# Expert results stored by token and choice with an indirect DMA, in an eight-core encoder layer

## The chip, the cores and the metric

The kernel runs on the 8 NeuronCores of one Trainium2 chip, one program on all of them, each core with its own half of one batch element's tokens (2048 tokens). The time is the device time in microseconds of the slowest core. Names: PE is TensorE (PEld its weight loads), DVE is VectorE, ACT is ScalarE, POOL is GpSimd, SP is SyncE, which here only issues DMAs. q0 is the DMA queue that POOL issues to, q1 the one of SP.

## What is computed

One encoder layer: RMSNorm and a projection, two groups of attention heads, an output projection with a residual, then a mixture of experts with a residual, then a final RMSNorm. The change is in the mixture of experts:

```
g_w, g_idx = top_k(softmax(h @ wg_r + bg_r), 1)
top_v, top_i = top_k(expert logits of that group, 2)
weights = g_w * softmax(top_v)
for e in range(16):
    a = silu(h @ w_gate[e]) * (h @ w_up[e])
    y = y + combine[:, e] * (a @ w_down[e])
x = rmsnorm(x + y)
```

So each token has two experts out of 16, a first and a second choice. A core has 2048 tokens and so 4096 pairs of token and choice.

## The kernel before

Attention and the output projection fill the first 1100 us. While the output projection runs (the block that begins at L985), the router's logits are made tile by tile (128 tokens are a tile), `choose` picks the two experts of each token, and `rank` and `place` count how many tokens each expert has before a given one. `order_experts` sorts the experts by their number of tokens. `tell` builds with matmuls a table that says which token sits in which slot: `who` (L1156) carries the token's row inside its tile and the tile's number, `where` the slot. `room_left` checks that every expert fits its room and works out `moved_by`, the distance by which an expert's rows move when the experts are sorted. The last step, L1224, writes `ids`: for each slot the number of its token.

The expert at place r in the sorted order gets a fixed room of ROOM[r] slots: 512, 448, 448, 384, 384, 352, 320, 320, 288, 288, 288, 256, 256, 256, 224, 224, in all 5248 slots in 46 tiles of up to 128 slots. An expert's tokens fill its room from the front. 4096 slots hold a token. The other 1152 have `ids` 0 and are handled as though they held token 0. If an expert overflows its room the whole core takes a dense path, which does not run here.

The sparse path: for each expert r PE turns the token rows (`turn_x`, L1558), makes gate and up products in four steps (`gate_up`), of which the first, `gate_up(r + 1, 0)`, stands ahead of the down products of expert r, then the down products of each tile (L155, in PSUM banks 4 to 6). DVE (L1537) and ACT (L1500) copy half a row each from PSUM to one of four buffers `ysb`; SP stores a buffer to `ys_scratch` in DRAM as soon as both halves are there (L1450), and the copy of tile t waits until the store of tile t - 4 has landed. All fetches are POOL's, in this order written out by hand (`sparse_pool`): the token rows of expert r (`token_rows`, L950, an indirect DMA by `ids`; tile t waits until tile t - 4 is turned), its gate and up weights (`weight_rows`, L943, 1 MB each, an indirect DMA by expert; they wait until the gate and up products of expert r - 2 are done, since weights have two buffers), and its down weights (these wait for the last down product of expert r - 2).

After the last expert POOL waits until every store has landed and fetches the results back, by token: for each tile of 128 tokens and each choice an indirect DMA by `pos` of 128 rows of 4 KB (L1483, 32 of them, into 12 buffers of 512 KB that were the weights' buffers). DVE adds each, times its weight, to x2 (L1545), ACT sums the squares (L1394), DVE scales (L1404), and SP stores the tile to `out` (L1410).

The lines that the change touches in the expert stage and the tail:

```
e.dma_start(out=ys_d[row:row + m, :], in_=ysb[t % 4][0:m, :]).then_inc(ys_out[t % 4], 16)          # L1450, SP
e.indirect_dma_start(out=ygl[i % NY], out_offset=None, in_=ys_d[:, :],
                     in_offset=bass.IndirectOffsetOnAxis(ap=pos[:, i % 2, i // 2:i // 2 + 1], axis=0),
                     bounds_check=bcreg, oob_is_err=False).then_inc(yg_in[i % NY], 16)              # L1483, POOL
```

## Time and profile before

| | |
|---|---|
| median of 3 runs | 1508.91 us (1508.84 to 1508.94) |
| the profiled execution | 1506.86 us |
| its span, core 7, the slowest | 1504.9 us |
| spans of the eight cores | 1489.5 to 1504.9 us |
| PE / DVE / ACT / POOL busy in the span | 80% / 48% / 52% / 22% |
| DMA, mean over the span | 137 GB/s |

The profile is of the slowest core of one execution. The stretches that matter below are, in us from the span's start: the end of routing (1097 to 1117), the expert stage (1128 to 1412) and the tail (1412 to 1505).

### The profile page before, as it was taken

How to read it: one execution, taken by the hardware profiler on the slowest of the kernel's cores; microseconds unless marked ns; L12 is line 12 of the kernel's file. 1: busy time of each engine (PE TensorE's matmuls, PEld its weight loads, DVE VectorE, ACT ScalarE, POOL GpSimd, SP SyncE). 2: the span in 40 equal slices, each digit the busy share in tenths (PEclk: the TensorE clock that was granted, in tenths of full speed). 3: DMA queues.
4: the chain of work that ended last, by engine and by line, in shares of the span. 5: the costliest groups of instructions: out<-in, count | busy, mean ns of one | idle time of the engine just before them, and what ended most of it. 6: DMA issues, size and time to landing. Idle time of an engine off the chain costs nothing. (4 is left out here: it accounts for less than half of the span.)

```text
span 1504.9 us, 32057 instructions; the slowest of 8 cores (1489.5 to 1504.9 us)
## 1 busy us (share of the span) xinstructions
PE 1200.5 (80%) x11394; PEld 707.5 (47%) x11394; DVE 715.1 (48%) x1597; ACT 786.7 (52%) x1068; POOL 335.1 (22%) x410
## 2 busy tenths in 40 slices
PE   0899998999999799997887888699728999897300
PEld 0344444666656544444444444366524555565200
DVE  1566661656555641116474646146533333332277
ACT  1244446999989722128999999544302222221122
POOL 0233332111111101111111111011113333332270
PEclk9999998999999989997989989899858999999755
DMA  8433312777767625656777667533127899999597
GB/s 176 118 126 113 87 55 43 87 93 93 84 81 92 71 44 70 68 72 85 87 84 86 85 84 86 122 128 99 64 84 218 292 295 321 297 305 296 188 313 279
DMA packets 74990, 205.89 MB, mean 137 GB/s; under 512 B 11024, under 2 KB 18192, under 8 KB 68688
## 3 DMA queue, kind: packets, MB, share of 16 engines
q0 software_dynamic: 51104, 136.62, 50.0%
q1 hardware_dynamic: 23728, 67.17, 13.2%
q8 instruction: 99, 1.62, 0.5%
q14 instruction: 59, 0.48, 0.1%
HBM read 228.41 MB, written 84.41 MB: 208 GB/s over the span
## 5 line engine op out<-in xcount | busy, mean ns | idle before, releaser
L209 PE MATMUL pair<-s_QT,s_KT 64*128 64x256 bf16 (+1 forms) x2304 | 234.5, 280 | 51.5 <-ACT s_PTf L190 41.3
L190 ACT ACTIVATE s_PTf<-pair 128x1024 bf16<-128x1024 f32 (+1 forms) x288 | 263.6, 1036 | 10.2 <-PE pair L209 8.8
L190 ACT ACTIVATE s_PT<-pair 128x1024 bf16<-128x1024 f32 (+1 forms) x288 | 262.0, 1030 | 11.0 <-PE pair L209 10.5
L659 PE MATMUL bank<-s_V,s_PT 128*128 128x129 bf16 x2240 | 179.7, 224 | 8.4 <-DVE s_PT L200 5.9
L659 PEld LDWEIGHTS bank<-s_V,s_PT 128*128 128x128 bf16 x2240 | 129.7, 99 | 68.6 <-issue 68.0
L209 PEld LDWEIGHTS pair<-s_QT,s_KT 64*128 64x128 bf16 x2304 | 80.4, 95 | 114.2 <-issue 83.4
L895 PE MATMUL bank<-s_Vp,s_PTf 128*128 128x65 bf16 x2240 | 126.5, 201 | 8.4 <-DVE s_PTf L200 6.6
L895 PEld LDWEIGHTS bank<-s_Vp,s_PTf 128*128 128x128 bf16 x2240 | 91.1, 101 | 74.2 <-issue 73.7
L155 PE MATMUL bank<-s_Otok,s_hT 128*128 128x512 bf16 x512 | 120.8, 380 | 0.0
L1358 ACT ACTIVATE s_sg<-pair 128x288 f32<-128x288 f32 (+7 forms) x64 | 28.4, 444 | 137.2 <-PE pair L155 137.2
L1363 DVE TENSOR_TENSOR s_aT<-s_sg,pair 128x288 bf16<-128x288 f32 (+7 forms) x64 | 31.7, 496 | 131.0 <-PE pair L155 131.0
L848 DVE TENSOR_TENSOR s_Vp<-s_V,s_eb 128x780 bf16<-128x780 bf16 (+7 forms) x32 | 87.4, 2731 | 11.2 <-PEq L697 6.0
L200 DVE TENSOR_TENSOR s_PTf<-s_PTf,s_maskf 128x768 bf16<-128x768 bf16 x64 | 39.1, 623 | 101.0 <-ACT s_PTf L190 97.3
L155 PE MATMUL bank<-s_wdb,s_aT 128*128 128x512 bf16 (+3 forms) x368 | 84.9, 386 | 1.0 <-DVE s_aT L1363 1.0
L166 POOL DMA_DIRECT2D wg_scratch<-wg x64 | 33.1, 517 | 206.1 <-ACT s_PT L190 93.5
L155 PEld LDWEIGHTS bank<-s_Otok,s_hT 128*128 128x128 bf16 x512 | 50.3, 98 | 60.8 <-issue 1.1
L166 POOL DMA_DIRECT2D wu_scratch<-wu x64 | 33.1, 518 | 202.7 <-ACT s_PTf L190 88.0
L200 DVE TENSOR_TENSOR s_PT<-s_PT,s_eb 128x768 bf16<-128x768 bf16 x64 | 39.2, 624 | 80.0 <-ACT s_PT L190 79.3
L166 POOL DMA_DIRECT2D wd_scratch<-wd x64 | 33.2, 518 | 191.6 <-ACT s_PTf L190 78.5
L757 DVE CAST s_KT<-pair 128x512 bf16<-128x512 f32 x32 | 21.8, 690 | 106.8 <-PE pair L155 106.8
L716 ACT ACTIVATE s_V<-bank 128x512 bf16<-128x512 f32 x32 | 19.2, 600 | 98.4 <-PE bank L155 98.4
L155 PE MATMUL pair<-s_hT,s_wKf 128*128 128x512 bf16 x256 | 62.6, 391 | 8.6 <-PEq L558 8.6
(218 smaller groups left out, 1875.3 us busy)
## 6 DMA issues: line engine op xcount, KB each, us to landing
ys_scratch<-s_ysb SPq DMA_DIRECT2D x36, 512.0 KB, 10.2
s_Otok<-xb SPq DMA_DIRECT2D x32, 512.0 KB, 4.0
wg_scratch<-wg POOLq DMA_DIRECT2D x64, 256.0 KB, 5.3
wu_scratch<-wu POOLq DMA_DIRECT2D x64, 256.0 KB, 5.3
wd_scratch<-wd POOLq DMA_DIRECT2D x64, 256.0 KB, 5.7
s_xc<-xb SPq DMA_DIRECT2D x16, 512.0 KB, 3.6
out<-s_xgT SPq DMA_DIRECT2D x16, 512.0 KB, 8.8
hm_scratch<-s_hmb SPq DMA_DIRECT2D x16, 256.0 KB, 2.1
```

What stands on the lines that cost most here:

```text
L155: last = e.matmul(out=out_ap, lhsT=l, rhs=r, start=(k == 0), stop=(k == n - 1))
L166: e.dma_start(out=dst[ex * 128:(ex + 1) * 128, cols], in_=w[ex][:, cols]).then_inc(turned16[ex], 16)
L190: e.activation(out=PT[:, g % RING, :].rearrange("p (z n) -> p z n", z=2)[:, :, 0:n], in_=pairs[g % 2][:, :].rearrange("p (z n) -> p z n", ...
L200: e.tensor_tensor(out=v, in0=v, in1=mk.unsqueeze(1).broadcast_to([128, 2, n]), op=ALU.min).then_inc(s["masked"], 1)
L209: mm = e.matmul(out=banks[2 * (g % 2) + z][:, k * 256:(k + 1) * 256 - q0], lhsT=KT[64 * z:64 * z + 64, st["d"], kb * 128:(kb + 1) * 128], ...
L659: mm = e.matmul(out=banks[4 + 2 * (u % 2) + z][:, q * 129:(q + 1) * 129], lhsT=PT[:, g % RING, at0:at0 + 128], rhs=V[:, st["kb"] + k, st[" ...
L716: e.activation(out=V[:, n, :, :].rearrange("p d (z w) -> p (d z) w", z=2)[:, :, 0:64], in_=bk.rearrange("p (h w) -> p h w", h=8), func=AF. ...
L757: e.tensor_copy(out=KT[:, d, blk * 512:(blk + 1) * 512], in_=banks[k % 4]).then_inc(k_kept, 1)
L848: e.tensor_tensor(out=Vp[u % 2][:, 0:nk, :].rearrange("p n (z w) -> p n z w", z=2), in0=V[:, 0:nk, d, :].rearrange("p n (z w) -> p n z w", ...
L895: mm = e.matmul(out=banks[4 + u % 4][:, o0:o0 + 65], lhsT=PT[:, g % RING, at0:at0 + 128], rhs=Vp[u % 2][:, st["kb"] + k, z * 65:(z + 1) * 65],
L1358: e.activation(out=sg[gq % 2][:, 0:n], in_=banks[0 if gq % 2 == 0 else 2][:, 0:n], func=AF.Silu).then_inc(s["silued"], 1)
L1363: e.tensor_tensor(out=aT[b2][:, ft, 0:n], in0=sg[gq % 2][:, 0:n], in1=banks[1 if gq % 2 == 0 else 3][:, 0:n], op=ALU.mult).then_inc(s["act ...
```

## The change

Results are stored by POOL with an indirect DMA, each row at 2 * token + choice of a `ys_scratch` of 4096 rows, so that the two results of a token lie side by side. `who` now carries 2p + 1 or 2p + 2 (p the token's row in its tile) and the tile's number is weighed with 256, so that a slot's table entry is 1 + 2 * token + choice, and 0 where the slot is empty. From it come `yid`, the row to store to, and `ids`, `yid` shifted right by one. An empty slot gets 1e6 added and is out of bounds in both, so neither its fetch nor its store is done. Since rows of `xg` that are not fetched are still turned and multiplied, four buffers are zeroed once at the start. The tail reads 256 rows, 1 MB, for a tile of 128 tokens, with a plain DMA of 8 KB for each partition, also issued by POOL. `moved_by` and `pos` are gone.

```diff
-            e.tensor_scalar(out=who[:, :, 0:64], in0=hit[:], scalar1=pcol, scalar2=None, op0=ALU.mult)
+            for c in range(2):
+                e.tensor_scalar(out=who[:, 4 * c:4 * c + 4, 0:64], in0=hit[:, 4 * c:4 * c + 4, :], scalar1=who_of[c],
+                                scalar2=None, op0=ALU.mult)
...
-                            for per_rho, out in ((room_of, over), (row_of, moved_by)):
-                                step(e.tensor_tensor(out=scr[:], in0=byrho[:], in1=per_rho.unsqueeze(2).broadcast_to([128, 16, 16]), op=ALU.mult))
-                                step(e.tensor_reduce(out=out[:], in_=scr[:].rearrange("p r e -> p e r"), axis=AX.X, op=ALU.add))
+                            step(e.tensor_tensor(out=scr[:], in0=byrho[:], in1=room_of.unsqueeze(2).broadcast_to([128, 16, 16]), op=ALU.mult))
+                            step(e.tensor_reduce(out=over[:], in_=scr[:].rearrange("p r e -> p e r"), axis=AX.X, op=ALU.add))
...
-                            step(e.tensor_tensor(out=moved_by[:], in0=moved_by[:], in1=ebase[:, 0, :], op=ALU.subtract))
+                        for i in range(4):
+                            e.memset(xg[i][:], 0.0)
...
-                        e.tensor_copy(out=ids[:], in_=banks[2][:, 64:64 + NT]).then_inc(ids_ok, 1)
+                        found = banks[2][:, 64:64 + NT]
+                        step(e.tensor_scalar(out=empty[:], in0=found, scalar1=0.0, scalar2=1.0e6, op0=ALU.is_equal, op1=ALU.mult))
+                        step(e.scalar_tensor_tensor(out=yid[:], in0=found, scalar=-1.0, in1=empty[:], op0=ALU.add, op1=ALU.add))
+                        e.tensor_scalar(out=ids[:], in0=yid[:], scalar1=1, scalar2=None, op0=ALU.logical_shift_right).then_inc(ids_ok, 1)
...
-                    for t in range(NT):
-                        r, j, m = slot_tile(t)
-                        row = ROW[r] + 128 * j
-                        e.wait_ge(sp["y_v"], t + 1)
-                        e.wait_ge(sp["y_a"], t + 1)
-                        e.dma_start(out=ys_d[row:row + m, :], in_=ysb[t % 4][0:m, :]).then_inc(ys_out[t % 4], 16)
...
+                    def results(r):
+                        for t in range(FIRST[r], FIRST[r + 1]):
+                            m = slot_tile(t)[2]
+                            e.wait_ge(sp["y_v"], t + 1)
+                            e.wait_ge(sp["y_a"], t + 1)
+                            e.indirect_dma_start(out=ys_d[:, :], out_offset=bass.IndirectOffsetOnAxis(ap=yid[0:m, t:t + 1], axis=0),
+                                                 in_=ysb[t % 4][0:m, :], in_offset=None,
+                                                 bounds_check=bcreg_y, oob_is_err=False).then_inc(ys_out[t % 4], 16)
...
                         weights(r)
                         down_weights(r)
+                        if r >= 2:
+                            results(r - 2)
+                    results(NEXP - 2)
+                    results(NEXP - 1)
...
-                    e.wait_ge(pos_ok, 1)
-                    for i in range(32):
-                        if i >= NY:
-                            e.wait_ge(yg_used, i - NY + 1)
-                        e.indirect_dma_start(out=ygl[i % NY], out_offset=None, in_=ys_d[:, :],
-                                             in_offset=bass.IndirectOffsetOnAxis(ap=pos[:, i % 2, i // 2:i // 2 + 1], axis=0),
-                                             bounds_check=bcreg, oob_is_err=False).then_inc(yg_in[i % NY], 16)
+                    for tk in range(16):
+                        if tk >= NY:
+                            e.wait_ge(yg_used, 2 * (tk - NY + 1))
+                        e.dma_start(out=ygl[tk % NY], in_=ys_d[256 * tk:256 * (tk + 1), :].rearrange("(p c) n -> p (c n)", c=2)).then_inc(yg_in[tk % NY], 16)
```

POOL's instructions in the loop over the experts, from the down weights at place 7 to the weights at place 8, before (s_xg are token rows, s_wg and s_wgb gate weights, s_wu and s_wub up weights, s_wdb down weights):

```order
L943 DMA s_wdb<-wd_scratch,s_widx 128x4096
L950 DMA s_xg<-hm_scratch,s_ids 128x1024 x2
L950 DMA s_xg<-hm_scratch,s_ids 32x1024
L943 DMA s_wg<-wg_scratch,s_widx 128x4096
L943 DMA s_wu<-wu_scratch,s_widx 128x4096
```

and of the change, at the same place:

```order
L942 DMA s_wdb<-wd_scratch,s_widx 128x4096
L1464 DMA ys_scratch<-s_ysb,s_yid 4096x1024 x3
L949 DMA s_xg<-hm_scratch,s_ids 128x1024 x2
L949 DMA s_xg<-hm_scratch,s_ids 32x1024
L942 DMA s_wg<-wg_scratch,s_widx 128x4096
L942 DMA s_wu<-wu_scratch,s_widx 128x4096
```

The stores of expert r - 2 now stand in POOL's stream, behind the down weights of expert r and ahead of the token rows of expert r + 1, and go through q0 in that order.

DVE at the end of routing, before:

```order
L1188 TENSOR_TENSOR s_ct_scr<-s_ct_byrho,s_ct_rk 128x256
L1189 TENSOR_REDUCE s_moved_by<-s_ct_scr 128x16
L1190 TENSOR_TENSOR s_ct_over<-s_ct_count,s_ct_over 128x16
L1191 TENSOR_REDUCE s_ct_cmax<-s_ct_over 128x1
L1192 TENSOR_SCALAR s_ovf<-s_ct_cmax 128x1
L1193 TENSOR_TENSOR s_moved_by<-s_moved_by,s_ebase 128x16
L1165 CAST s_ct_table<-pair 128x128
L1224 CAST s_ids<-pair 128x46
```

and of the change:

```order
L1193 TENSOR_TENSOR s_ct_over<-s_ct_count,s_ct_over 128x16
L1194 TENSOR_REDUCE s_ct_cmax<-s_ct_over 128x1
L1195 TENSOR_SCALAR s_ovf<-s_ct_cmax 128x1
L1169 CAST s_ct_table<-pair 128x128
L1229 TENSOR_SCALAR s_ct_empty<-pair 128x46
L1230 SCALAR_TENSOR_TENSOR s_yid<-pair,s_ct_empty 128x46
L1231 TENSOR_SCALAR s_ids<-s_yid 128x46
```

Three steps on `moved_by` are gone from ahead of the table's copy, and two steps are added behind the last matmul.

## Rows read from the trace of the kernel before

**Rows 1.** The page, DMA share in tenths in 40 equal slices of the span.

```profile
DMA  8433312777767625656777667533127899999597
```

**Rows 2.** PE by stretches: length, busy (instructions), granted clock, DMA share, GB/s.

```profile
1141.00:1200.00 59.00, 56.88 (x348) 1.00 0.82 262
1200.00:1240.00 40.00, 40.00 (x254) 1.00 0.97 298
1240.00:1395.00 155.00, 136.06 (x1019) 0.96 0.99 306
```

**Rows 3.** Waits of PE, 1128 to 1413: us in total, times, longest.

```profile
PE pair L155 <- DMA s_wub<-wu_scratch,s_widx: 12.2, 4, 5.2
PE pair L155 <- DMA s_wu<-wu_scratch,s_widx: 6.3, 2, 3.8
PE bank L1558 <- DMA s_xg<-hm_scratch,s_ids: 1.1, 1, 1.1
```

**Rows 4.** DMA, 1240 to 1395: queues (packets, MB, share of 16 engines), and one issue group.

```profile
q0 software_dynamic: 5708, 35.16, 79.0%
q1 hardware_dynamic: 3355, 12.04, 19.2%
...
s_xg<-hm_scratch,s_ids POOLq DMA_INDIRECT x22, 12.1
```

**Rows 5.** One short stretch, all engines: PE, PEld, DVE, ACT, POOL, clock, DMA share, GB/s.

```profile
1190.00:1195.00 5.00, 5.00 (x40) 3.03 (x38) 2.24 (x4) 0.54 (x1) 2.02 (x2) 1.00 1.04 421
```

**Rows 6.** DVE at the end of routing: start, us, instruction.

```profile
1112.34 0.42 DVE L1188 TENSOR_TENSOR s_ct_scr<-s_ct_byrho,s_ct_rk 128x256 f32<-128x256 f32 x1
...
1113.90 0.17 DVE L1190 TENSOR_TENSOR s_ct_over<-s_ct_count,s_ct_over 128x16 f32<-128x16 f32 x1
1114.18 0.17 DVE L1191 TENSOR_REDUCE s_ct_cmax<-s_ct_over 128x1 f32<-128x16 f32 x1
...
1114.71 0.18 DVE L1193 TENSOR_TENSOR s_moved_by<-s_moved_by,s_ebase 128x16 f32<-128x16 f32 x1
1115.06 0.29 DVE L1165 CAST s_ct_table<-pair 128x128 bf16<-128x128 f32 x1 [0.17 <-DVE s_moved_by L1193]
```

**Rows 7.** DVE: a memset earlier in the program, and the first addition of the output projection.

```profile
L734 DVE MEMSET s_V<- 128x256 bf16 x1 | 0.3, 272 | 1.4 <-PEq L558 1.4
...
969.93 0.69 DVE L1199 TENSOR_TENSOR s_x<-pair,s_xc 128x512 f32<-128x512 f32 x1 [13.33 <-PE pair L155]
```

**Rows 8.** POOL and PE around the down products at place 10.

```profile
1326.85 1.00 POOL L943 DMA_INDIRECT s_wdb<-wd_scratch,s_widx  x1 [10.56 <-PE bank L1558]
1328.12 1.01 POOL L950 DMA_INDIRECT s_xg<-hm_scratch,s_ids  x1 [0.28 <-issue]
...
1334.55 5.45 PE L155 MATMUL bank<-s_wdb,s_aT 128*128 128x512 bf16 x24
```

**Rows 9.** The stores by SP in the whole stage: ns min/median/max of an issue, and landing.

```profile
L1450 SPq DMA_DIRECT2D ys_scratch<-s_ysb x46: 317/320/506, 1160.4 to 1412.5; - x46
...
DMA to landing us min/median/max: 2.6/9.8/16.2
```

**Rows 10.** The tail's first fetch on POOL and first addition on DVE.

```profile
1417.35 1.00 POOL L1483 DMA_INDIRECT s_wg<-ys_scratch,s_pos  x1 [30.01 <-DMA ys_scratch<-s_ysb]
...
1422.89 1.28 DVE L1545 SCALAR_TENSOR_TENSOR s_x<-s_wg,s_w,s_x 128x1024 f32<-128x1024 f32 x1 [11.16 <-DMA s_wg<-ys_scratch,s_pos]
```

**Rows 11.** The tail: queues in 1418 to 1500, and DVE near the end.

```profile
q0 software_dynamic: 4608, 16.78, 68.3%
q1 hardware_dynamic: 2047, 7.46, 22.2%
...
1490.53 2.67 DVE L1545 SCALAR_TENSOR_TENSOR s_x<-s_wu,s_w,s_x 128x1024 f32<-128x1024 f32 x2
...
1494.65 2.66 DVE L1545 SCALAR_TENSOR_TENSOR s_x<-s_wub,s_w,s_x 128x1024 f32<-128x1024 f32 x2
...
1499.34 1.28 DVE L1404 SCALAR_TENSOR_TENSOR s_xgT<-s_x,s_ssc,s_aT 128x1024 f32<-128x1024 f32 x1 [0.17 <-DVE s_ssc L1400]
```

More of the change, by code:

```diff
@@ L115, in build @@
     iota_d = din("iota", [128, 128], BF16)
-    rk_d = din("rk", [128, 354])
+    rk_d = din("rk", [128, 356])
     hm_d = nc.dram_tensor("hm_scratch", [2048, 1024], BF16).ap()
@@ L138, in build @@
         bcreg = es.enter_context(nc.gpsimd.register("bcreg"))
+        bcreg_y = es.enter_context(nc.gpsimd.register("bcreg_y"))
         br_sp = es.enter_context(nc.sync.register("br_sync"))
@@ L912, in build @@
             posall = sb(pc, "posall", [128, 2, 16], F32)
-            pos = sb(pc, "pos", [128, 2, 16], I32)
             ids = sb(pc, "ids", [128, NT], I32)
+            yid = sb(pc, "yid", [128, NT], I32)
             widx = sb(pc, "widx", [128, 16], I32)
-            moved_by = sb(pc, "moved_by", [128, 16], F32)
             comb = sb(pc, "comb", [128, 16, 16], F32)
@@ L991, in build @@
                 iota = ct("iota", [128, 128], BF16)
-                rk = ct("rk", [128, 354])
+                rk = ct("rk", [128, 356])
+                who_of = [rk[:, 354:355], rk[:, 355:356]]
+                empty = ct("empty", [128, NT])
                 pcol, weigh2, tkc = rk[:, 0:1], rk[:, 1:2], rk[:, 2:18]
@@ L1086, in _ @@
                         e.reg_mov(bcreg, 2047)
+                        e.reg_mov(bcreg_y, 4095)
                         for tk in range(16):
@@ L1431, in dve_shares @@
                     e.tensor_tensor(out=dd[:], in0=m2, in1=m1, op=ALU.subtract).then_inc(diff_ok, 1)
-                    step(e.tensor_tensor(out=ohm[:], in0=oh[:], in1=moved_by[:].unsqueeze(1).unsqueeze(1).broadcast_to([128, 2, 16, 16]),
-                                         op=ALU.mult))
-                    step(e.tensor_reduce(out=m12[:], in_=ohm[:], axis=AX.X, op=ALU.add))
-                    e.tensor_tensor(out=pos[:], in0=posall[:], in1=m12[:], op=ALU.add).then_inc(pos_ok, 1)
                     e.wait_ge(rt_exp, 2)
@@ L1540, in sparse_dve @@
                         if tk < 16:
-                            for i in (2 * tk, 2 * tk + 1):
-                                e.wait_ge(yg_in[i % NY], 16 * (i // NY + 1))
-                                if i % 2 == 1:
-                                    e.wait_ge(yg_used, i)
-                                e.scalar_tensor_tensor(out=x2[:, tk, :], in0=ygl[i % NY], scalar=w12[:, i % 2, tk:tk + 1],
+                            e.wait_ge(yg_in[tk % NY], 16 * (tk // NY + 1))
+                            for c in range(2):
+                                if c == 1:
+                                    e.wait_ge(yg_used, 2 * tk + 1)
+                                e.scalar_tensor_tensor(out=x2[:, tk, :], in0=ygl[tk % NY][:, 1024 * c:1024 * (c + 1)],
+                                                       scalar=w12[:, c, tk:tk + 1],
                                                        in1=x2[:, tk, :], op0=ALU.mult, op1=ALU.add).then_inc(yg_used, 1)
@@ L1619, in dense_dve @@
                     dve_shares(e)
-                    e.wait_ge(pos_ok, 1)
-                    e.tensor_tensor(out=oh[:], in0=oh[:], in1=w12[:].unsqueeze(3).broadcast_to([128, 2, 16, 16]), op=ALU.mult).then_inc(pos_ok, 1)
-                    e.wait_ge(pos_ok, 2)
+                    e.tensor_tensor(out=oh[:], in0=oh[:], in1=w12[:].unsqueeze(3).broadcast_to([128, 2, 16, 16]), op=ALU.mult).then_inc(spread, 1)
+                    e.wait_ge(spread, 1)
                     e.tensor_tensor(out=comb[:], in0=oh1, in1=oh2, op=ALU.add)
@@ L1792, in _ranking @@
     p = np.arange(128)
-    rk = np.zeros((128, 354), np.float32)
+    rk = np.zeros((128, 356), np.float32)
     rk[:, 0] = p
-    rk[:, 1] = np.where(p < 64, 1.0, 128.0)
+    rk[:, 1] = np.where(p < 64, 1.0, 256.0)
     rk[:, 2:18] = np.arange(16)
@@ L1807, in _ranking @@
     rk[:, 338:354] = np.arange(16)
+    rk[:, 354] = 2 * p + 1
+    rk[:, 355] = 2 * p + 2
     return rk
```

9 lines of the change are left out of this document (3 added, 6 removed).

## The prediction

> **What bounds the kernel now.** The change begins to act at the end of routing, so I read the slices of the page first. From slice 32 of 40 on (1166 us) the DMA share is 8 or 9 tenths but for the slice in which the tail begins and the last one [rows 1]; between the first slice and there it is 1 to 7. Then PE by stretches: 56.88 of 59 us busy in 1141 to 1200, 40.00 of 40 in 1200 to 1240, and 136.06 of 155 in 1240 to 1395, with the DMA share at 0.82, 0.97 and 0.99 and the last at 306 GB/s [rows 2]. So the first five experts or so are bound by PE, the later ones by transfers. PE's waits say which: 12.2 + 6.3 us for up weights and 1.1 us for token rows [rows 3], together 19.6 us. That is the most that lighter traffic can give back ahead of the last expert's end. The queue table of 1240 to 1395 has the price of a byte: q0 moved 35.16 MB in 79.0% of 16 engines, q1 12.04 MB in 19.2% [rows 4]. With 155 us x 16 = 2480 engine-us this is 55.7 engine-us a MB on q0 and 39.5 on q1. The tail is the third place: 16.78 MB read and 7.46 MB written in 82 us at 90.5% of the engines [rows 11].
>
> **The change, part by part.**
>
> *Routing.* The two steps on moved_by run from 1112.34 to 1113.90, and the subtraction from 1114.71 to 1115.06 [rows 6]. They stand ahead of the table's copy on DVE, which PE and then the fetch of the first tokens wait for: -1.56 - 0.35 = -1.9 us. Behind the last matmul stand two new steps on 46 columns. The nearest rows are the small steps, 0.28 us from start to start (1113.90 to 1114.18) [rows 6]: +0.6 us. Splitting who in two costs one more start, 0.1 us. Sum -1.2 us; between 0 (if the room check's end comes last after all) and -1.9.
>
> *Memsets.* Four of 128 x 1024. The nearest row is 0.27 us for 256 columns [rows 7], so at most 1.1 us each, 4.4 in all, and DVE sits idle for 13.33 us there [rows 7] because PE's first projection isn't done. I take 0. Without that cover they would cost up to 4.4 us.
>
> *Fewer bytes in the expert stage.* The room is 5248 slots, 4096 have tokens (two for each of 2048), so 1152 or 22.0% go. In 1240 to 1395 the stores are all of q1's 12.04 MB; 22% is 2.65 MB, times 39.5 / 16 = 6.5 us. 22 gathers were issued beside 26 stores (two bytes a slot in the gather for four in the store): 12.04 / 2 x 22 / 26 = 5.1 MB, of which 22% is 1.12 MB, times 55.7 / 16 = 3.9 us. Together -10.4 us, all on the path, since each expert's up weights are what PE waits for there. Bounds: 0, and the 19.6 us of rows 3, which the bytes saved before 1240 (DMA share 0.97 already from 1200) and a shorter queue could reach.
>
> *Stores moved from q1 to q0.* The stored bytes that remain, 9.4 MB, could keep q1's price or take q0's: 0, or 9.4 x (55.7 - 39.5) / 16 = +9.5 us. I take 0, since they stay writes of 4 KB rows and it is a write that has q1's price; q0's price is that of reads. 46 issues of about 1.27 us from start to start (1326.85 to 1328.12) [rows 8] come onto POOL, which was idle for 10.56 us in front of one fetch of down weights [rows 8]. What is queued behind them on POOL are the token rows of the next expert and its weights: with three stores, 3.8 us later. The weights' transfers stand behind 2.5 MB in q0 then (8 us at 306 GB/s), so I take 0 for it.
>
> *The last store.* POOL takes 1.00 us for an indirect issue, SP 0.32 [rows 8, 9], and everything waits for this one: +0.7 us. The Trainium skill, "DMA: Bandwidth & Descriptors", section on latency, says that the first byte comes about 0.6 us after a DMA of SP and about 1 us after one of POOL, by which this term would be +0.4; the sum goes by the rows.
>
> *The tail.* The same 16.78 MB are read, in rows of 8 KB where they had 4 KB, and DVE, ACT and SP do what they did. Is a long row cheaper? In the tail q0 had 82 x 16 x 0.683 / 16.78 = 53.4 engine-us a MB with 4 KB rows [rows 11], in the expert stage 55.7 with weights of 8 KB rows for the most part [rows 4]. So long rows were not cheaper, and I take 0. The first half tile took 5.54 us from POOL's start to DVE (1417.35 to 1422.89) [rows 10]; now DVE waits for 1 MB, some 1.3 us more, but the second half, the next issue, is there with it. The best case: DVE at its undisturbed pace, 4.12 us a tile (1490.53 to 1494.65) [rows 11], is through 16 tiles in 65.9 us. It took 77.7 (1422.89 to 1500.62) [rows 10, 11]. So between -11.8 and +3 (two terms of 1.3 us, the wait at the start and one at the end). The three steps that leave the shares' part of DVE lie under PE's first products, and are 0.
>
> **Sum.** -1.2 - 10.4 + 0.7 = -10.9 us against the profiled execution: 1506.9 - 10.9 = 1496.0. That execution is 2.05 us under the median of the runs, so in their terms 1508.9 - 10.9 = 1498.0.
>
> **The rivals.**
>
> *A. The busiest DMA engine keeps its load.* Tokens fill a tile from the front, so the empty slots are the tile's last partitions. If each of the 16 engines serves its own partitions, those at the end save much and those at the front little. Routing the reference's inputs gives on core 7, with blocks of partitions, 308 of 328 rows for the busiest engine, -6% where the mean is -22%. The gain then is 10.4 x 6 / 22 = 2.8 us, and the time 1508.9 - 1.2 - 2.8 + 0.7 = 1505.6. The Trainium skill says in the same page, under how many engines a DMA uses, that a DMA is shared out by its slowest dimension, each engine getting its own part; by that rule this rival holds. Against it: the engines can move 421 GB/s [rows 5] where the stage runs at 306, a ratio of 1.38, so that something outside the engines holds them back; an engine that has more to do can catch up when the others leave the memory free. If instead the remaining stores take q0's price, the time is nearly the same: 1508.9 - 1.2 - 10.4 + 9.5 + 0.7 = 1507.5.
>
> *B. The tail is faster too.* Rows of 8 KB, 16 issues instead of 32 and one wait for two halves let DVE come near its pace. With 8 of the 11.8 us: 1490.0. For it: longer packets may win more turns against the stores to out; against it the price of long rows above.
>
> *C. Slower: the ring of four result buffers.* A store was issued as soon as its tile was copied; now it waits for the whole expert, the down weights' issue and q0's order. At place 10: down weights issued at 1326.85, the first store of place 9 would follow at 1328.12, where now token rows stand [rows 8]. What POOL issues there lands in 12.1 us in the middle [rows 4]: at 1340.2. The down products of place 10 begin at 1334.55 and take 5.45 for three tiles [rows 8], so the second tile's copy, which needs that buffer, is due at 1338.2. It waits 2.0 us, PE runs out of PSUM banks and stops. Eight experts have three tiles: +16 us, 1508.9 - 10.9 + 16 = 1514.0. It decides where landing from issue is over 10 us. Against it: landing gets shorter as the bytes get fewer, and gate and up weights no longer share the engines with stores, so they arrive sooner; for it: 12.1 is over 10 already, and stores by SP took 9.8 in the middle [rows 9].
>
> *D. The empty slots are moved or cost the same all the same.* The stage gives nothing: 1508.9 - 1.2 + 0.7 = 1508.4.
>
> **How the numbers follow.** Forecast 0.55 (own range 1493 to 1503), A 0.12, B 0.14, C 0.12, D 0.05, and 0.02 for something far faster. About 0.2%, 3.0 us, is what a measurement of this kernel tells from no change, so faster is under 1505.9. Faster: 0.55 + 0.14 + 0.02 + half of A = 0.77. Same: the other half of A, and D = 0.11. Slower: C, 0.12. The range reaches from 1488 (B, with some of its bound) to 1508.5 (D) and leaves out C and the ends.
>
> **What would show it.** In the profile after: in the stretch like 1240 to 1395 PE's idle time of 18.9 us falls to 8 or so, and its waits for up weights from 18.5 to 8; q1 moves nothing in the stage; bytes of the whole span fall by 1152 x 6 KB = 7.1 MB; the tail from the last product to the end stays at 93 us within 2. Wrong would be: a wait of DVE's or ACT's copies at L1537's and L1500's place for the stores (C); PE's waits unchanged while bytes fall (A); a tail shorter by 5 us or more (B).

## The result and the profile after

The changed kernel takes 1552.24 us, median of 5 runs (1535.88 to 1619.19), beside 1508.94 us (1508.84 to 1553.32, 5 runs) of the kernel before. The ratio is 1.023, with a 95% interval from 1.015 to 1.032. It is slower, where the forecast was 1498.0 us and faster. The profiled execution of after took 1536.69 us. In some executions a die runs at a lower granted clock (about 0.8 to 0.9) well ahead of the expert stage, so ratios and intervals here and below compare fast executions alone, medians and ranges are of all, e3, e9, e11 and e13 stand without a ratio, and of a profiled execution only dies that this does not touch are read.

The spans of all cores (us from first to last instruction, and the granted clock of TensorE as a share of full speed) of after come first, since they split the question in two:

```profile
core 0: 1480.5 us, clock 0.917
core 1: 1469.6 us, clock 0.923
...
core 5: 1535.1 us, clock 0.911
...
die 0 (median of its cores): 1475.1 us, clock 0.920
die 1 (median of its cores): 1522.1 us, clock 0.914
```

Before, the dies stood at 1496.5 and 1500.8 us. So die 0 **gained 21 us** by the change, about double what the sum had, and die 1 **lost 21**. The program is done when the slowest core is, so only the loss is seen in the time. In every execution of after it was die 1 that was late; in the profiled executions on other chips below it was always the same die of a chip, on some of them die 0. I call it the held die, and the other the free one.

Stretches of after: length, busy time of PE, PEld, DVE, ACT and POOL, clock, DMA share, GB/s. First core 0 (free die), then core 5 (held die), to be laid beside [rows 2]:

```profile
1141.00:1200.00 59.00, 56.66 (x339) 29.65 (x342) 19.95 (x32) 11.40 (x20) 25.96 (x26) 1.00 0.71 238
1200.00:1240.00 40.00, 39.90 (x260) 22.92 (x260) 14.79 (x25) 9.86 (x18) 19.19 (x20) 1.00 0.87 282
1240.00:1380.00 140.00, 133.36 (x1024) 91.40 (x1032) 49.17 (x90) 31.06 (x65) 76.46 (x77) 0.99 0.93 308
```

```profile
1141.00:1200.00 59.00, 50.53 (x288) 25.83 (x286) 16.64 (x26) 10.21 (x18) 22.96 (x23) 0.97 0.58 199
1200.00:1240.00 40.00, 33.93 (x208) 18.62 (x206) 10.84 (x17) 7.12 (x13) 16.94 (x17) 0.91 0.61 212
1240.00:1380.00 140.00, 115.94 (x765) 70.64 (x766) 39.10 (x68) 24.05 (x48) 57.57 (x59) 0.90 0.67 219
```

On the free die PE is idle for 6.6 us of the last 140, against 18.9 of 155 before, and the engines of the DMA have room (0.93). On the held die PE is idle for 24 us of 140, its clock falls to 0.90, and the DMA share is 0.67: it is not the transfers that are short there. The waits of core 5 from 1128 to 1440 (total, times, longest) say what is. "Remote" is a releaser that the profile cannot name:

```profile
DVE s_aT L1369 <- remote: 42.0, 8, 7.7
ACT s_sg L1364 <- remote: 36.3, 8, 5.6
PE pair L156 <- ACT s_sg L1364: 22.3, 8, 4.7
...
POOL s_wgb L942 <- remote: 13.3, 5, 2.9
...
PE pair L156 <- DVE s_xgT L1521: 11.9, 3, 4.5
...
PE pair L156 <- DMA s_wu<-wu_scratch,s_widx: 1.2, 1, 1.2
```

PE's waits for up weights, 18.5 us in [rows 3], are 1.2 us here. In their place PE waits for ACT and DVE, and these for nothing with a name: 86.7 to 128.5 us on each core of the held die between 1110 and 1450, and 0 on the free die. Before, these waits sum to 5.1 and 11.4 us on two cores and 0 on the others. On the free die PE hardly waits for weights any more either (core 0, 1128 to 1440):

```profile
PE pair L156 <- DMA s_wu<-wu_scratch,s_widx: 2.0, 1, 2.0
PE pair L156 <- DMA s_wub<-wu_scratch,s_widx: 1.1, 1, 1.1
```

The timeline of core 5 shows what happens at such a place (start, duration, instruction, idle time before it):

```profile
1273.93 0.99 POOL L942 DMA_INDIRECT s_wdb<-wd_scratch,s_widx  x1 [8.85 <-ACT s_ysb L1505]
...
1275.19 1.02 POOL L1464 DMA_INDIRECT ys_scratch<-s_ysb,s_yid  x1 [0.27 <-issue]
...
1278.47 0.44 ACT L1364 ACTIVATE s_sg<-pair 128x320 f32<-128x320 f32 x1 [3.17 <-PE pair L156]
...
1278.68 1.26 PE L156 MATMUL pair<-s_xgT,s_wg 128*128 128x320 bf16 x8
...
1281.57 0.93 POOL L949 DMA_INDIRECT s_xg<-hm_scratch,s_ids  x1 [0.27 <-issue]
1282.82 0.49 DVE L1369 TENSOR_TENSOR s_aT<-s_sg,pair 128x320 bf16<-128x320 f32 x1 [5.23 <-remote]
...
1284.49 0.44 ACT L1364 ACTIVATE s_sg<-pair 128x320 f32<-128x320 f32 x1 [5.59 <-remote]
...
1285.24 2.01 PE L156 MATMUL pair<-s_xgT,s_wgb 128*128 128x320 bf16 x8 [4.21 <-ACT s_sg L1364]
```

DVE's product needs the copy of ACT that ended at 1278.91 and starts 3.9 us later, at 1282.82. ACT's next step needs a gate product of PE that ended by 1279.94 and starts at 1284.49. Meanwhile POOL issues seven indirect DMAs one behind the other (down weights, three stores, three token fetches), 1273.93 to 1282.50. What the others wait for comes 0.3 to 2 us behind the end of that row. The same place on core 0, of the free die:

```profile
1270.92 0.99 POOL L942 DMA_INDIRECT s_wdb<-wd_scratch,s_widx  x1 [3.92 <-ACT s_ysb L1505]
...
1274.58 0.44 ACT L1364 ACTIVATE s_sg<-pair 128x320 f32<-128x320 f32 x1 [2.18 <-PE pair L156]
...
1275.62 0.49 DVE L1369 TENSOR_TENSOR s_aT<-s_sg,pair 128x320 bf16<-128x320 f32 x1 [1.48 <-PE pair L156]
...
1281.30 1.00 POOL L942 DMA_INDIRECT s_wub<-wu_scratch,s_widx  x1 [0.30 <-issue]
```

There the row is even longer, nine issues from 1270.92 to 1282.30, and DVE starts 0.6 us after ACT's end.

DVE's wait on core 5 tends to grow with the row in front of it: 7.7 us behind a row of eight issues (1181.76 to 1191.61), 4.9 to 5.3 behind rows of seven, 5.2 behind one of six (1336.74 to 1344.09), 3.8 behind one of five (1391.45 to 1397.55).

The packets of the whole span of after, and its queues:

```profile
DMA packets 72686, 198.82 MB, mean 130 GB/s; under 512 B 12494, under 2 KB 19662, under 8 KB 64336
...
q0 software_dynamic: 54784, 151.04, 49.4%
q1 hardware_dynamic: 17744, 45.67, 9.6%
```

### The profile page after: what moved, and what is told of

The parts are those of the page before. It is cut to its first block and busy times, and to the rows that moved or that the text cites. A ratio compares the mean times of both kernels' runs of the same rounds, so it can differ in the third digit from the quotient of the medians.

```text
span 1535.1 us, 32015 instructions; the slowest of 8 cores (1469.6 to 1535.1 us)
## 1 busy us (share of the span) xinstructions
PE 1208.6 (79%) x11394; PEld 708.9 (46%) x11394; DVE 718.3 (47%) x1601; ACT 785.7 (51%) x1068; POOL 349.8 (23%) x440
## 2 busy tenths in 40 slices
DMA packets 72686, 198.82 MB, mean 130 GB/s; under 512 B 12494, under 2 KB 19662, under 8 KB 64336
## 5 line engine op out<-in xcount | busy, mean ns | idle before, releaser
L210 PE MATMUL pair<-s_QT,s_KT 64*128 64x256 bf16 (+1 forms) x2304 | 230.9, 276 | 54.9 <-ACT s_PTf L191 43.8
L1505 ACT ACTIVATE s_ysb<-bank 128x512 f32<-128x512 f32 (+3 forms) x46 | 27.4, 596 | 86.3 <-PE bank L156 83.7
## 6 DMA issues: line engine op xcount, KB each, us to landing
out<-s_xgT SPq DMA_DIRECT2D x16, 512.0 KB, 10.4
```

The costliest lines, as they stand in the source:

```text
L210: mm = e.matmul(out=banks[2 * (g % 2) + z][:, k * 256:(k + 1) * 256 - q0], lhsT=KT[64 * z:64 * z + 64, st["d"], kb * 128:(kb + 1) * 128], ...
L1505: e.activation(out=ysb[t % 4][0:m, 512:1024], in_=banks[4 + (2 * t + 1) % 3][0:m, :], func=AF.Copy).then_inc(sp["y_a"], 1)
```

## The experiments

The runs are named e0 to e17. The measure beside the time is the length of the expert stage on each core, from the start of the first token fetch on POOL to the end of the last down product, since the stages ahead differ by several us between executions. Before it is 292 to 298 us on every core, in after 272 to 274 on the free die and 314 to 338 on the held one. The remote waits are summed over 1110 to 1450 us.

**Is it the skipping?** First the change as it is once more, on another chip.

> The changed kernel as it is, beside its variants on one chip. In its first profile cores 4 to 7 took 1504.8 to 1535.1 us and cores 0 to 3 1469.6 to 1485.9, and only cores 4 to 7 had waits of DVE, ACT and POOL that the profile puts down to 'remote' (87 to 129 us a core). If this belongs to the program, it comes again: time 1535 to 1555, cores 4 to 7 some 30 us or more over cores 0 to 3, with these waits on cores 4 to 7 alone. If it belonged to that chip or those runs, the two dies lie within 10 us and the time is 1480 to 1490.

Measured: 1536.54 us, ratio 1.016 (1.008 to 1.025). Die 0 is the held one here: stage 311 to 336 us and 78 to 116 us of remote waits a core, die 1 272 to 276 us and none. Then three kernels that undo the skipping of both sides, of the stores, and of the fetches:

```diff
-step(e.tensor_scalar(out=empty[:], in0=found, scalar1=0.0, scalar2=1.0e6, op0=ALU.is_equal, op1=ALU.mult))
+step(e.scalar_tensor_tensor(out=empty[:], in0=found, scalar=0.0, in1=rk[:, 356:402], op0=ALU.is_equal, op1=ALU.mult))
...
+step(e.tensor_scalar(out=fid[:], in0=found, scalar1=1.0, scalar2=-1.0, op0=ALU.max, op1=ALU.add))
+e.tensor_scalar(out=ids[:], in0=fid[:], scalar1=1, scalar2=None, op0=ALU.logical_shift_right).then_inc(ids_ok, 1)
```

The first edit (columns 356 to 401 hold a spare row for each slot) lets empty slots store, the second lets them fetch token 0. With both:

> Nothing is out of bounds: empty slots fetch token 0 again and store their row to a spare row of ys_scratch of their own, still by POOL's indirect DMA. Theory S (the rows out of bounds are the cause: q0 had 2304 more packets of 4 or 8 bytes, one for each row that is left out, on each side): the waits put down to 'remote' are gone, the dies are within 10 us, time 1495 to 1512, PE's waits for weights back to 15 to 30 us. Theory Q (the stores by POOL's indirect DMA on q0 are the cause, by their queue or by their scattered rows): cores 4 to 7 still show these waits and 1520 us or more.

Measured: 1544.1 us, ratio 1.019 (1.010 to 1.028); held die 321 to 345 us, remote waits 92 to 118; free die 297 to 305. With the first alone (only fetches left out):

> Only the fetches of empty slots are out of bounds; their stores go to spare rows. Theory S1 (rows left out of stores are the cause): no 'remote' waits, dies within 10 us, time 1490 to 1505. Theory S2 (rows left out of fetches are the cause): waits on cores 4 to 7 as in the change, 1520 us or more. If each left-out row does the same on either side: about half the excess, 1505 to 1525.

Measured: 1544.91 us, ratio 1.022 (1.013 to 1.031); held die 315 to 338 us, 90 to 130 us of remote waits. With the second alone (only stores left out):

> Only the stores of empty slots are out of bounds; their fetches read token 0. Theory S1: waits put down to 'remote' on cores 4 to 7 as in the change, 1520 us or more. Theory S2: none, dies within 10 us, time 1485 to 1505. Equal shares: 1505 to 1525.

Measured: 1565.17 us (1542.49 to 1577.03); held die 309 to 343 us, 75 to 141 us of remote waits. So the hold is there with and without rows out of bounds: they are not its cause. (The rows left out show as 1726 more packets under 512 B in after than in e1, 12494 against 10768 on core 5, and not as the 2304 of e1's expectation.) And on the free die the skipping gives 300.6 - 273.6 = 27 us of stage (means of e1 and e0).

**Is it the queue, the index, or the scatter?** On the base of the kernel before, its stores are moved to POOL at the place where the change has them, first as plain transfers:

```diff
+def results(r):
...
+        e.dma_start(out=ys_d[row:row + m, :], in_=ysb[t % 4][0:m, :]).then_inc(ys_out[t % 4], 16)
```

> The kernel before with one part of the change alone: the 46 stores are issued on POOL, two experts late and after the next expert's weights, as plain transfers to the rows in order; the fetches and the tail are those of before. Theory Q1 (the queue: what moves on POOL's own queue beside the matmuls holds the signals between engines up on one die): 1525 to 1550 us, one die 30 us longer than the other, and there 80 to 120 us of waits of DVE, ACT and POOL in 1110 to 1450 us whose releaser the profile does not know (remote). Theory Q2 or Q3 (it takes row indices, or rows scattered over the scratch): within 1500 to 1520 us, dies within 10 us of each other, remote waits below 20 us a core. Theory Q4 (the late and bunched issue holds the four result buffers up): 1515 to 1530 us on both dies alike, with waits of the copies at the down product for ys_scratch.

Measured: 1520.68 us, ratio 1.006 (1.003 to 1.010). Stage 297 to 302 us on both dies, remote waits 0 to 1.9. The moved stores cost some 4 us of stage and 3 us of tail (means over the cores) and hold nothing. Rival C's wait does appear here: the copies wait 1.2 to 16.9 us a core for `ys_scratch`, and little of it reaches the stage. POOL on core 7, between a fetch of down weights and three of token rows:

```profile
1266.92 0.99 POOL L943 DMA_INDIRECT s_wdb<-wd_scratch,s_widx  x1 [5.19 <-ACT s_ysb L1506]
1267.90 1.66 POOL L1468 DMA_DIRECT2D ys_scratch<-s_ysb  x3
...
1272.49 0.93 POOL L950 DMA_INDIRECT s_xg<-hm_scratch,s_ids  x1 [0.27 <-issue]
```

So here too POOL is busy in one piece, for 6.5 us, with only four indirect issues in it. Then as indirect stores, by a table that names the same rows in the same order:

```diff
-e.dma_start(out=ys_d[row:row + m, :], in_=ysb[t % 4][0:m, :])
+e.indirect_dma_start(out=ys_d[:, :], out_offset=bass.IndirectOffsetOnAxis(ap=yrow[0:m, t:t + 1], axis=0), in_=ysb[t % 4][0:m, :], in_offset=None, bounds_check=bcreg_y, oob_is_err=False)
```

> As the run with plain stores on POOL, but each store is an indirect one, by a table of row numbers that names the same rows in the same order, so nothing is scattered, nothing is skipped, and the tail is that of before. Theory Q2 (the row index, with one 4 KB packet a row written by POOL's library, is what costs): 1525 to 1550 us with 80 to 120 us of remote waits on the cores of one die, and the plain run without them. Theory Q3 (the scatter of the rows over 16 MB): like the kernel before or 5 to 15 us over it, remote waits below 20 us. Theory Q1: like the plain run, 1525 to 1550.

Measured: 1549.68 us, ratio 1.024 (1.018 to 1.031); held die 312 to 338 us and 91 to 118 us of remote waits. As many packets and bytes as the plain one (74991; 205.92 and 205.90 MB), nothing scattered: neither the queue nor the scatter does it, but the indirect issue. An indirect store takes some 1.27 us of POOL and a plain one 0.55, so POOL's piece is also longer in e5 than in e4. Against the length of POOL's work as the cause speaks e15 below: its row of five indirect issues lasts 6.0 us (core 3, 1282.76 to 1288.79), less than the 6.5 us of e4, and its die is held.

**The two other parts alone.** Only the fetches of empty slots are left out, SP stores as before (the table's entries are one larger, so that 0 is an empty slot, and the four buffers are zeroed as in the change):

```diff
...
-e.tensor_copy(out=ids[:], in_=banks[2][:, 64:64 + NT]).then_inc(ids_ok, 1)
+step(e.tensor_scalar(out=empty[:], in0=found, scalar1=0.0, scalar2=1.0e6, op0=ALU.is_equal, op1=ALU.mult))
+e.scalar_tensor_tensor(out=ids[:], in0=found, scalar=-1.0, in1=empty[:], op0=ALU.add, op1=ALU.add).then_inc(ids_ok, 1)
```

> The kernel before with only the fetch half of the skipping: empty slots get an index out of bounds and fetch nothing; SP stores as before, plainly and in order, and the tail is that of before. By my prediction's price of 3.9 us for the fetched bytes: 1503 to 1507 us. If the load of the busiest DMA engine does not fall with the rows left out: 1508 to 1510. If rows left out cost as much as rows moved and the three vector operations add: 1510 to 1512. Theory Q in all its forms: no remote waits, as POOL stores nothing.

Measured: **1495.91 us, ratio 0.989 (0.985 to 0.993)**, faster than both kernels, by 1.1% than the one before. Stage 275 to 283 us on all cores, in the mean 16.7 us less than before where 3.9 were expected; remote waits 0 to 3.1 us. Core 7 of it, the stretches and PE's waits for transfers from 1128 to 1413:

```profile
1240.00:1380.00 140.00, 127.84 (x996) 86.41 (x994) 47.62 (x87) 29.25 (x62) 47.92 (x48) 1.00 0.99 323
```

```profile
PE pair L155 <- DMA s_wub<-wu_scratch,s_widx: 4.2, 2, 2.3
...
PE pair L155 <- DMA s_wu<-wu_scratch,s_widx: 2.1, 1, 2.1
```

The waits for up weights fell from 18.5 us to 6.3, and the clock rose from 0.96 to 1.00: a product takes 127.84 / 996 = 128.4 ns where it took 136.06 / 1019 = 133.5 [rows 2], which is 5.2 us on 1019 of them. 12.2 + 5.2 = 17.4 us, and core 7's stage is 17.5 us shorter. The clock rose where the waits went; no run changes one without the other. Only the tail changed (the results are still stored in the order of the experts, so this kernel leaves out the right pairing of results and tokens and computes something else, with the same amount of work):

> The kernel before with only the tail changed: 16 plain reads of 8 KB runs from POOL's plain queue in place of 32 indirect ones of 4 KB rows. The rows are still stored in order of the experts, so what is added to each token is another token's result (left out: the right pairing of rows and tokens). If the tail is bound by the vector work and the last transfers' latency: 1506 to 1510 us, tail from the last product to the end 93 us give or take 2. If the indirect reads were what bound it: 1495 to 1503 us. If the 8 KB reads collide with the output stores: 1510 to 1520 us.

Measured: 1506.43 us, ratio 0.999 (0.995 to 1.003). The tail, from the last product to the end, has a mean of 87 us over the cores, where before has 92; the time does not show it. Two cores of it, both of the die that is held on this chip, have 43 and 44 us of remote waits with stages of 297 and 295 us, as before. Core 6:

```profile
1281.70 1.00 POOL L943 DMA_INDIRECT s_wdb<-wd_scratch,s_widx  x1 [4.94 <-PE bank L1556]
...
1286.89 0.69 DVE L1513 COPY s_xgT<-bank 128x1024 bf16<-128x1024 bf16 x1 [2.87 <-remote]
...
1287.56 0.93 POOL L950 DMA_INDIRECT s_xg<-hm_scratch,s_ids  x1 [2.23 <-remote]
```

That is behind three indirect issues alone (down weights and two token fetches), and DVE waits 1.7 to 3.0 us in this way at eleven places. So short rows hold signals too, if less; such waits can lie under PE's work, and the length of the stage decides.

**What in the indirect store holds the signals?** The stores are issued one at a time, each behind a token fetch:

```diff
 token_rows(e, t)
+if r >= 3:
+    results(r - 3, slice(j, j + 1 if j < n - 1 else None))
...
-if r >= 2:
-    results(r - 2)
```

> The change with the indirect stores of an expert issued one by one, each behind a token fetch of a later expert, instead of three or four in a row. In the profile of the change the signals on the affected die are late once per expert, by 5.2 us after a row of three stores and 7.7 us after a row of four. Theory B (signals wait for the whole row of stores that is under way, some 1.8 us for each, and PE's two or three products of lead hide a single one): remote waits in 1110 to 1450 us fall below 40 us a core, stage from first fetch to last product 275 to 290 us on both dies, time 1475 to 1495. Theory T (each store delays the signals by its own 1.8 us wherever it stands, and nothing hides it): remote waits 80 us and more in pieces of 1 to 2.5 us, stage over 310 us on one die, time 1525 to 1550. Rival C of the prediction (ring of four buffers, as stores come later still) would show as waits of the copies for ys_scratch on both dies, +5 to +15 us.

Measured: 1538.5 us, ratio 1.013 (1.008 to 1.018), 78 to 168 us of remote waits on the held die. By the sum of the waits this looked like theory T, but they come in pieces of up to 12.4 us, and POOL's timeline shows that the edit did not do what I meant by it. Fetches and stores now alternate in the same unbroken row of seven or eight indirect issues (core 5):

```profile
1272.16 1.00 POOL L949 DMA_INDIRECT s_xg<-hm_scratch,s_ids  x1 [0.27 <-issue]
1273.43 1.03 POOL L1464 DMA_INDIRECT ys_scratch<-s_ysb,s_yid  x1 [0.27 <-issue]
1274.73 1.03 POOL L949 DMA_INDIRECT s_xg<-hm_scratch,s_ids  x1 [0.27 <-issue]
```

That was the hint for what follows. (In one execution of e8, of which no trace was kept, two cores of the other die took 1513 and 1520 us as well, so the rule of one die is not without exception.) Next, rows of half the bytes (`ysb` and `ys_scratch` in bf16):

> The change with result rows of half the bytes (bf16, 2 KB, read in the tail as runs of 4 KB); as many rows, stores and indices. Theory Y (the delay goes by bytes written): pieces of 2.5 us in place of 5.2, remote waits 30 to 50 us a core, stage 285 to 300 us on the affected die, time 1490 to 1505. Theory R (it goes by rows or by stores): pieces of 5 us, remote waits 80 us and more, stage over 310 us, time 1515 to 1535 (the tail, with half the bytes to read, gives 5 to 10 us).

Measured: 1537.87 us (1518.14 to 1591.76, two of four executions at 1518 and 1524), waits in the same pieces of 5.3 and 7.5 us, 94 to 119 us a core, held stage 311 to 332. Not the bytes. The bound of the store's index set to 0, so that next to nothing is written (this kernel leaves out the experts' part of the output, and its tail reads as many bytes from another scratch):

```diff
-e.reg_mov(bcreg_y, 4095)
+e.reg_mov(bcreg_y, 0)
```

> The change with the bound of the stores' index at 0, so that practically every row is out of bounds: all 46 stores are issued with all indices, and write nothing (left out: the experts' part of the output; the tail reads other data of the same size from the scratch of the weights). Theory I (it is the work on POOL or the reading of the index that delays the signals, not the written data): remote waits stay 80 us and more on one die, stage over 305 us there, 1520 or more. Theory W (the written rows do it): no remote waits, stage 265 to 275 us on both dies, time 1455 to 1475.

Measured: 1569.27 us (1546.19 to 1596.28), held stage 309 to 372 us, 90 to 178 us of remote waits. Theory W is out: stores that write next to nothing hold the signals just as well.

**The row of issues.** One wait is added to the change, so that the token fetches stand behind the last gate and up product, together with the weights, and the row breaks:

```diff
+if r >= 2:
+    e.wait_ge(sp["gated"], 8 * (r - 1))
 for t in range(FIRST[r], FIRST[r + 1]):
     e.wait_ge(xg_turned, t - 3)
     token_rows(e, t)
```

> The change with one added wait on POOL: the token fetches of the next expert wait, as its weights do, until the last gate and up product of the expert before is done. Theory N (what holds the signals up on one die is a long unbroken row of indirect issues on POOL: in the change seven or eight, down weights, three or four stores, three fetches, and the signals arrive 1 to 3 us after the last; four in a row, as in the kernel before, do no harm): rows of four or five and then five, remote waits below 30 us a core, stage 272 to 285 us on both dies, time 1475 to 1492. Theory I without the row (each indirect store on POOL costs, however placed): remote waits 80 us and more, 1525 to 1550. What speaks against a gain even under N: token rows come later, and a wait of PE's turns for them may take its place, 1 to 3 us an expert.

Measured: 1506.99 us, ratio 0.992 (0.989 to 0.996), where the change on this chip had 1.016. As many stores, fetches and bytes as the change, and one wait more. Core 1, of the held die, has 1.1 us of remote waits in all; the other three have 4 to 28, where e0 has 78 to 116 on these cores. The stage fell from 311 to 336 us there to 286 to 302, which is still 16 us in the mean over the free die (274 to 280), and on cores 0 and 1 hardly any of that stands as a remote wait; theory N had 272 to 285 on both dies and at most 1492 us. POOL on core 1:

```profile
1249.96 1.05 POOL L949 DMA_INDIRECT s_xg<-hm_scratch,s_ids  x1 [3.17 <-PE pair L156]
...
1251.85 0.49 DVE L1369 TENSOR_TENSOR s_aT<-s_sg,pair 128x320 bf16<-128x320 f32 x1 [2.10 <-issue]
...
1255.07 1.00 POOL L942 DMA_INDIRECT s_wub<-wu_scratch,s_widx  x1 [0.27 <-issue]
...
1258.21 0.98 POOL L942 DMA_INDIRECT s_wdb<-wd_scratch,s_widx  x1 [2.14 <-ACT s_ysb L1507]
```

Five issues, a pause, four issues, and DVE goes on in the middle of the first row. The converse, indirect fetches that move nothing, in a kernel with no indirect store at all (e6 plus these):

```diff
+if r >= 2:
+    e.wait_ge(nothing_in, 16 * FIRST[r - 2])
+    for t in range(FIRST[r - 2], FIRST[r - 1]):
+        e.indirect_dma_start(out=none[:, t - FIRST[r - 2]], out_offset=None, in_=hm_d.rearrange("a (b c) -> (a b) c", c=64),
+                             in_offset=bass.IndirectOffsetOnAxis(ap=far[:, 0:1], axis=0), bounds_check=bcreg, oob_is_err=False).then_inc(nothing_in, 16)
```

> The version with SP's plain stores and without the fetches of empty slots (1495.9 us elsewhere), and where the change has its three or four indirect stores POOL here issues as many indirect fetches that have all their indices out of bounds, so that they move nothing. Theory N (the row of issues): 60 us and more of remote waits a core on one die, stage over 305 us there, time 1515 to 1545. Theory that it takes stores (an index on the side that is written): no remote waits, stage 275 to 285, time 1493 to 1500.

Measured: 1562.15 us (1544.86 to 1611.2), held die 327 to 359 us with 91 to 157 us of remote waits, free die 277 to 281. The time is above the 1515 to 1545 us of theory N. Neither stores nor data are needed, nor many packets: the 42 empty fetches add 1345 to the 74990 of e6, 32 each. Its core 1 shows the hold at its plainest:

```profile
1251.92 0.32 PE L155 MATMUL pair<-s_xgT,s_wu 128*128 128x384 bf16 x1
...
1252.78 0.33 PE L155 MATMUL pair<-s_xgT,s_wu 128*128 128x384 bf16 x1 [0.54 <-issue]
1253.64 0.10 PEld L155 LDWEIGHTS pair<-s_xgT,s_wu 128*128 128x128 bf16 x1 [0.78 <-issue]
1254.51 0.32 PE L155 MATMUL pair<-s_xgT,s_wu 128*128 128x384 bf16 x1 [1.40 <-issue]
...
1255.38 0.34 PE L155 MATMUL pair<-s_xgT,s_wu 128*128 128x384 bf16 x1 [0.55 <-issue]
...
1256.39 0.87 ACT L1367 ACTIVATE s_sg<-pair 128x384 f32<-128x384 f32 x2 [10.57 <-remote]
```

The profile names nobody that PE waits for here. With its weight loads it starts one instruction each 0.86 us or so, right at the end of POOL's row (seven issues, 1244.19 to 1252.79) and for 3 us behind it. So it isn't the semaphores alone that seem to come late; PE's own issue slows too. With one and with two empty fetches for each expert:

> As the run with empty fetches on POOL, but one for each expert in place of three or four: rows of five indirect issues (down weights, one empty, three token fetches), six for the experts of four tiles. If the harm sets in only with long rows: remote waits below 15 us a core, stage 276 to 285 us on both dies, 1493 to 1505 us. If each issue costs its own share from the first on: remote waits a third of that run's, 30 to 50 us on one die, stage 295 to 305 there.

> Two empty fetches for each expert: rows of six and seven. If the harm sets in with long rows: between the run with one and that with three or four, nearer to the latter, remote waits 30 to 90 us a core on one die, stage 290 to 320 there, 1510 to 1535 us. If each costs its own share: two thirds of that run's, 60 to 100 us of remote waits.

Measured: with one 1504.18 us, ratio 0.992 (0.989 to 0.995), with two 1523.98, ratio 1.005 (1.002 to 1.008). For e15 neither forecast came true: remote waits are 5 to 42 us a core, and the held stage of 288 to 297 lies between the two. The dose, all with SP's plain stores and without the fetches of empty slots, as means over the four cores of a die (one profiled execution each; e6 ran on one chip, e15 and e16 on another, e13 on a third):

| most issues in a row for an expert of 3 tiles | stage, held die | stage, free die |
|---|---|---|
| 4 (e6) | 279.5 | 277.2 |
| 5 (one empty) | 291.5 | 277.7 |
| 6 (two empty) | 305.4 | 279.4 |
| 7 (three or four empty) | 345.2 | 278.4 |

In length of the stage the harm sets in at five and grows faster than the row; on the free die even three or four issues more cost no more than some 2 us.

**Versions that beat both.** e6 with result rows in bf16, so in half the bytes:

```diff
...
-ysb = [sb(c2, "ysb%d" % i, [128, 1024], F32) for i in range(4)]
+ysb = [sb(c2, "ysb%d" % i, [128, 1024], BF16) for i in range(4)]
...
```

> The version with only the fetches of empty slots left out and SP's plain stores, and with result rows in bf16. Stage: DMA no longer binds, PE busy throughout, 265 to 275 us where the version with float32 rows has 275 to 283. Tail: half of 16.78 MB read; if the tail is bound by DVE it stays 85 to 90 us, if by the reads 75 to 80. Time 1470 to 1490. No remote waits.

Measured: **1475.99 us, ratio 0.976 (0.972 to 0.980)**, stage 268 to 273 us, and again on another chip:

> The version with SP's plain stores, no fetches of empty slots and bf16 result rows once more, on the chip of these runs: ratio to the kernel before 0.972 to 0.980, no die over 10 us behind the other.

Measured: 1477.02 us, ratio 0.979 (0.974 to 0.984), tail 78 to 81 us. Its rounding of the experts' results to bf16 is a price in precision that the change does not pay. The change with both bf16 rows and the broken row of issues:

> The change with bf16 result rows and with the added wait on POOL that breaks the row of indirect issues. Theory N: no remote waits, stage 265 to 275 us on both dies, tail 82 to 90 us, time 1462 to 1478. Theory I: 1515 to 1540.

Measured: 1491.26 us, ratio 0.982 (0.976 to 0.989), held die 284 to 317 us, free die 270 to 275. Theory N had no remote waits and at most 1478 us here. The wait doesn't remove the hold wholly: 7 to 82 us of remote waits are left there.

## Why the prediction was wrong, point by point

**The step that failed** is the one of the stores moved to POOL: "46 issues of about 1.27 us from start to start", which "come onto POOL" and end in "so I take 0 for it". I priced what stands behind the stores on POOL and in q0, and took an issue on POOL as a matter of POOL alone. The runs showed a third cost: on one die, an unbroken row of indirect issues holds up the other engines, on core 5 for 3.8 us behind five issues up to 7.7 us behind eight. It adds 53 us to the stage there (326.4 against 273.2, means of after's dies). None of my rivals was this. C had the right sign and another mechanism; of it there is a trace, 5.5 + 2.7 us of waits of the copies for `ys_scratch` on core 0 (up to 16.9 us in e4), not the 16 us of stage that it had.

**Fewer bytes** was right as a mechanism and too small: 10.4 us in the sum, and on the free die the skipping gives 27. For the fetches alone the sum had 3.9 us and e6 gives 16.7. Two things were missing. I counted the bytes of 1240 to 1395 only (1.12 MB), where the whole stage saves 2.36 MB (205.89 to 203.53): by the same price 8.2 us. And the ceiling of 19.6 us, PE's waits, left out that PE's clock stood at 0.96 beside these waits; with a third of them left it is 1.00, and the products themselves are faster by 5.2 us.

**Rival A** had a gain of 2.8 us, and the free die gave back 27 (e6 16.7 for the fetches alone), so a busiest engine did not hold the gain down as A had it; the loads of single engines were not read. That was the rival beside which the Trainium skill's rule stood ("DMA: Bandwidth & Descriptors", on how many engines a DMA uses); no run here shows the rule itself. **D** is out: the stage gave more than nothing. That a row left out costs nothing is true of the time only, for the number of packets stays. With the tail's change alone (e7) 10768 packets are under 512 B, with the skipping beside it (after) 12494, of 72686 in both; for the fetches alone the count is 74990 before and in e6, on core 7:

```profile
DMA packets 74990, 205.89 MB, mean 137 GB/s; under 512 B 11024, under 2 KB 18192, under 8 KB 68688
...
DMA packets 74990, 203.53 MB, mean 137 GB/s; under 512 B 11598, under 2 KB 18766, under 8 KB 68688
```

**Stores moved from q1 to q0**: 0 taken, upper bound 9.5; e4, where all rows are stored, shows +3 to +5 us of stage on both dies and +0.6% in time. **The last store** let POOL go on 7.8 us after its issue ended on core 5; +0.7 us is below what these runs tell apart. **Memsets, routing**: nothing in the runs speaks against 0 and -1.2 us, and nothing isolates them.

**The tail**: I took 0 and a bound of -11.8 us, and said 93 us within 2. Core 5's is 93.0; the mean over the cores is 88, where before has 92, and e7 has 87. So rival B was right by 4 to 5 us of its 8, on a measure that the time hardly shows.

**What I said would show it** came true on the free die, mostly: PE's idle time in the late stretch went from 18.9 to 6.6 us (forecast 8), the waits for up weights from 18.5 to 3.1 (forecast 8), the bytes fell by 7.07 MB (forecast 7.1), and q1 moves nothing in the stage. All of it was read as the sign of a faster kernel; none of it could tell of a cost that sits on POOL's row and one die.

What stays open: on which path the row of issues meets the other engines, and why one die. The Trainium skill says ("GPSIMD Engine Reference", section "When to use GPSIMD") that a pair of the engine's cores writes the descriptors of a DMA issued there, one those of the read and one those of the write. No run here shows these cores. Rows out of bounds still show as small packets, which fits e11 and e13, where nothing is moved and the hold is there all the same; POOL's plain stores, with as many packets as e5's, did no harm. Open is also what keeps the held die of e12 and e14 behind the other once the row is broken. All times here come from profiled executions or from runs beside them. Whether the recording itself takes part in the hold, and whether an execution that records nothing has it, was not tried: this rival is open.

## What to carry to other kernels

Count what one engine issues in an unbroken row, not only what it issues in all: in this kernel four indirect issues on POOL cost no time, five cost 12 us over the stage on one die, and seven over 50. Where a change adds indirect transfers, keep something that takes time between them (it gave back most of the loss here, not all), or leave transfers that can be plain to SP (moved to POOL these stores cost 0.6% here as plain ones and 2.4% as indirect ones). When all cores run one program, read all cores first: the gain was in the trace of one die while the time told only of the other.

## What the hardware showed that I had not expected

- Rows of indirect issues on POOL delay the starts of PE, ACT, DVE and POOL itself, in single waits of up to 12.5 us (e11, core 7), on the cores of one die, the same one in all profiled executions on a chip, and not on the other; the profile puts these waits down to "remote". It needs neither data nor a store.
- Near the end of such a row PE started single instructions some 0.86 us apart (e13, core 1).
- Rows out of bounds take no packet away: the count stays 74990 with and without 1152 fetched rows left out; 574 packets more are under 512 B, and the bytes fall by 2.36 MB.
- As 12.2 us of waits went from PE, its granted clock rose from 0.96 to 1.00, which gave 5.2 us more.
